# Where the tensor engine waits for the turned rows behind the two norms, and where the sample queries are summed

## The chip, the cores and the metric

One core of one Trainium2 chip runs the whole kernel. The metric is the device time of one execution in microseconds (us). The kernel before takes 1320.03 us, the median of three runs (1319.01 to 1320.47). Its five engines run by themselves and meet only at semaphores: the tensor engine (PE, with its weight loads as PEld), the vector engine (DVE), the scalar engine (ACT), GpSimd (POOL) and SyncE (SP), which here only issues transfers.

## The reference, cut to what matters

One decoder layer is computed for 256 prompt tokens and 8 sample tokens that share one set of weights, all in float32:

```
x = LN(alpha*x + mixed @ w_out)                       # first norm
x = LN(alpha*x + memory_attention(x, mem_k, mem_v))   # second norm
x = LN(alpha*x + moe_ffn(x))                          # last norm

memory_attention: q = x @ w_q; probs = softmax(q k / 16); (probs v) @ w_o
moe_ffn:          logits = x @ w_router + b_router, the best 4 of 32 experts per token,
                  clamped SwiGLU with w_gate_up (1024 x 2048) and w_down (1024 x 1024)
```

`mixed` comes from a gated convolution and a dilated attention, which lie ahead of the part that changes.

## The kernel before, in words

The activations lie turned in SBUF as `xT`: 128 channels on the partitions, 8 chunks of channels (`DC`), and 264 columns, the 256 prompt tokens and then the 8 sample tokens. Weights and caches of the first stages come through `ring`, twelve slots of 1 MB that SyncE fills in the order of `stream()`, each as soon as `reader_done` says that its last reader is through. Behind them SyncE loads the experts' weights (`unit_load`, L610) into the same slots and four more, 2 MB at a time; it runs ahead of the tensor engine until every slot is full and then waits in `unit_read` for the tensor engine to have read one.

A norm (`layer_norm`, L1819 on the tensor engine, L1240 on the vector engine, L883 on the scalar engine) works on rows. The tensor engine turns `xT` back into two blocks of 128 token rows (L1825, 16 transposes into PSUM), the vector engine takes mean and variance (L1224), the scalar engine writes the normalised rows to `xh` (L892), and the tensor engine turns them again, chunk by chunk: chunks 0 to 3 into banks 2 to 5 (L1832), then chunks 4 to 7 into the same banks (L1839). Each chunk is copied to `xT` with gain and bias, even chunks by the scalar engine (L896, `s_lt_out`), odd ones by the vector engine (L1252, `s_lt_odd`). Ahead of chunk c of 4 to 7 the tensor engine waits for the copy of chunk c-4, which lies in its bank (L1837). At its end it waits for all eight copies (L1841, L1842).

Behind the first norm comes the query projection of the memory attention, `dense_half("wmq", i, ...)` for i of 0 to 3 (L1892, matmuls at L1611): even i takes chunks 0 to 3 of `xT`, odd i chunks 4 to 7; tiles 0 to 3 write banks 0 to 3. The sample tokens' queries are made apart: while the statistics of the first norm are taken, `sample_queries` (L1844) multiplies in four lanes of 32 partitions into banks 6 and 7, the vector engine copies these to `part_s` (L1248) ahead of its odd chunks, and `sum_sample_queries` (L1856) adds the lanes by a matmul with `pick_s`. That sum runs behind the first tile of `wmq` 0. From it the vector engine makes `qs_nat` (L1346), GpSimd sends it to memory (L759) and spreads it over the partitions (L725, `mqb`), and with that the vector engine takes six of the eight key scores (L1147), then its part of the prompt's memory attention (L1354), with the last two key scores between.

Behind the second norm comes the router (L1938, eight matmuls, one per chunk of `xT`, into bank 0), then rows and routing on all engines, the gather of the experts' tokens (L1975) and the loop over the experts: gate and up (L2003), scatter of the result before (L2061), down (L2043).

In the trace a float32 matmul of L1611, L1852, L1860 and L1938 has two records, a transpose has one.

Of the kernel before, what the change touches and what calls it, by code (L numbers as in the profile page):

```python
# [27 lines left out]
DC = D // P  # L28
NP_ = 256
# [115 lines left out]
def decoder_layer(nc, x_prompt, x_sample, mem_prompt, cache_win_k, cache_win_v, state_conv, cache_mem_k,  # L145
# [4 lines left out]
    with ctx:  # L150
        def sem(name):
            return ctx.enter_context(nc.semaphore(name))
# [31 lines left out]
        def view(a, *dims):  # L184
            n = int(np.prod(dims))
            v = arena[:, a:a + n] if a < ARENA else late[:, a - ARENA:a - ARENA + n]
            if len(dims) == 2:
                return v.rearrange("p (a b) -> p a b", a=dims[0])
            if len(dims) == 3:
                return v.rearrange("p (a b c) -> p a b c", a=dims[0], b=dims[1])  # L190
            return v
# [19 lines left out]
        xT = view(a_xT, DC, T)  # L211
# [200 lines left out]
        s_lt_out = sem("s_lt_out")  # L412
        s_lt_odd = sem("s_lt_odd")
# [49 lines left out]
        def arrived(eng, key):  # L463
            n = AT[key]
            if key[0] in ("qb", "mqb"):
                if key[0] == "qb":
                    eng.wait_ge(s_spread[key[1]], 16)
                else:
                    eng.wait_ge(s_mq[key[1]], 16)
                return  # L470
            eng.wait_ge(landed[n % RING], landed_at(n))
# [4 lines left out]
        def quarters(key):  # L476
            return slot(key).rearrange("p (k n) -> p k n", k=4)
# [307 lines left out]
        def _(act):  # L785
# [146 lines left out]
            for t, (_, n) in enumerate(TCH):  # L932
                act.wait_ge(s_x2, t + 1)
                b = (4, 6, 2)[t]
                if t == 0:
                    act.wait_ge(s_xz, 1)
                nc.scalar.copy(by_unit(x3[:, t, 0, :] if t < 2 else xs3[0:n, :]),
                               every_second(psf[0:n, 512 * b:512 * b + D])).then_inc(s_x1, 1)
            for t, (_, n) in enumerate(TCH):
                act.wait_ge(s_xr, t + 1)  # L940
                nc.scalar.copy(x3[:, t, 1, :] if t < 2 else mid_s[0:n, :],
                               rest[:, t, :] if t < 2 else rest_s[0:n, :]).then_inc(s_x2b, 1)
# [601 lines left out]
        def _(pe):  # L1544
# [53 lines left out]
            def dense_half(what, i, tiles, behind=None):  # L1598

                arrived(pe, (what, i))  # L1600
                w = quarters((what, i))
                count = len(tiles)
                n0 = TILE0[what] + count * (i // 2)
                for j in range(count):
                    n = n0 + j
                    if i % 2 == 0 and n >= 4:
                        pe.wait_ge(s_dn_out, n - 3)
                    out, lhs, rhs = tiles[j]
                    for k in range(4):
                        kk = 4 * (i % 2) + k  # L1610
                        ins = mm(out(n), lhs(w, k, kk), rhs(w, k, kk), start=(kk == 0), stop=(kk == 7))  # L1611
                    if i % 2:
                        ins.then_inc(s_dn, 1)
                    if i % 2 == 0 and j == count - 1:
                        ins.then_inc(s_half, 1)
                    if behind and j in behind:
                        behind[j]()

            def columns(x, width=T):

                return [(lambda n: ps[:, n % 4, 0:width],
                         lambda w, k, kk, j=j: w[:, k, P * j:P * j + P],
                         lambda w, k, kk: x[:, kk, 0:width]) for j in range(4)]
# [195 lines left out]
            def layer_norm(k, meanwhile=None):  # L1819

                pe.wait_ge(s_dn_out, 40 if k == 0 else 56)
                for t in range(2):
                    b = ROWB[t]
                    for c in range(DC):
                        ins = tp(psf[:, 512 * b + P * c:512 * b + P * c + P], xT[:, c, P * t:P * t + P], ident)  # L1825
                    ins.then_inc(s_ln, 1)
                if meanwhile:
                    meanwhile()
                for t in range(2):
                    pe.wait_ge(s_xh, 2 * k + t + 1)  # L1830
                    for c in range(4):
                        ins = tp(ps[:, 2 + c, P * t:P * t + P], xh[:, t, P * c:P * c + P], ident)  # L1832
                        if t == 1:
                            ins.then_inc(s_lt, 1)
                for c in range(4, DC):

                    pe.wait_ge(s_lt_odd if c % 2 else s_lt_out, 4 * k + (c - 4) // 2 + 1)  # L1837
                    for t in range(2):
                        ins = tp(ps[:, 2 + c % 4, P * t:P * t + P], xh[:, t, P * c:P * c + P], ident)  # L1839
                    ins.then_inc(s_lt, 1)  # L1840
                pe.wait_ge(s_lt_out, 4 * k + 4)  # L1841
                pe.wait_ge(s_lt_odd, 4 * k + 4)  # L1842

            def sample_queries():  # L1844

# [10 lines left out]
            def sum_sample_queries():  # L1856

                pe.wait_ge(s_mqs_out, 2)
                for half in range(2):
                    ins = mm(ps[0:NS, 6 + half, :], pick_s, part_s[:, 512 * half:512 * half + 512], start=True,  # L1860
                             stop=True)
                ins.then_inc(s_nat, 1)
# [19 lines left out]
            def means_then_keys():  # L1882
# [5 lines left out]
                                                2: lambda: sample_squares(0)})  # L1888
            pe.wait_ge(s_mkT_out, 4)
            layer_norm(0, sample_queries)  # L1890
            for i in range(4):
                dense_half("wmq", i, columns(xT, NP_), {0: sum_sample_queries} if i == 0 else None)  # L1892
            pe.wait_ge(s_dn_out, 48)
            for h in range(H, H + MH + 2):
                j = h - H
# [34 lines left out]
            dense_half("wmo", 2, out_columns, {1: lambda: sample_dense(1, "wmo"), 3: lambda: sample_columns(1)})  # L1930
            dense_half("wmo", 3, out_columns, {0: lambda: sample_means(1), 2: lambda: sample_squares(1)})
            layer_norm(1)

            pe.wait_ge(s_xs, 2)
            pe.wait_ge(s_late, 16)
            for c in range(DC):
                ins = mm(ps[0:NX, 0, 0:T], wr[:, c, :], xT[:, c, :], start=(c == 0), stop=(c == 7))  # L1938
            ins.then_inc(s_rt, 1)

# [212 lines left out]
```

## Time and profile before

| what | value |
|---|---|
| median of three runs | 1320.03 us (1319.01 to 1320.47) |
| the profiled execution, its own time | 1318.35 us |
| its span | 1316.6 us |
| mean granted clock of TensorE in it | 0.984 of full |
| busy: PE / DVE / ACT / POOL | 1225.2 / 375.5 / 202.3 / 39.0 us |
| transfers | 485.08 MB, 368 GB/s over the span |

Starts are counted from the start of the span; the 1.75 us between span and time lie around it. The profile gives the granted clock in parts of 2.4 GHz, so 0.50 is the lower level of 1.2 GHz.

### The profile page before, as it was taken

The numbers are of one execution on the slowest core, as the hardware profiler recorded it, in microseconds if no ns is written. First come the engines' busy times: TensorE is split into PE (matmuls) and PEld (weight loads), VectorE is DVE, ScalarE is ACT, GpSimd is POOL, SyncE is SP. The second block draws the span as 40 slices with busy tenths as digits, with TensorE's granted clock in tenths as the row PEclk, the third lists the DMA queues.
The fourth block names the chain that finished last, engine by engine and source line by source line (L and its number), as shares of the span: only waits on it lengthen the run. The fifth ranks groups of instructions, "written<-read, shape, count | busy, mean of one in ns | idle before, by whom it ended". The sixth has DMA issues, their size and how long they took to land.

```text
span 1316.6 us, 16323 instructions
## 1 busy us (share of the span) xinstructions
PE 1225.2 (93%) x6536; PEld 579.1 (44%) x6536; DVE 375.5 (29%) x921; ACT 202.3 (15%) x334; POOL 39.0 (3%) x62
## 2 busy tenths in 40 slices
PE   7999999989879999999999898989899898989996
PEld 6994456676543343343333233333323233333332
DVE  3646542471353122121121302122020202112123
ACT  4442320121130110100101010110101011010101
POOL 2201000000010000000000000000000000000001
PEclk8999999999889999999999999999999999999998
DMA  9985687387939999999999999999999999999994
GB/s 327 251 271 183 200 252 275 128 328 292 408 136 407 426 427 427 427 428 430 427 427 428 428 426 431 427 427 429 427 425 431 427 427 429 427 425 430 425 426 171
DMA packets 62628, 485.08 MB, mean 368 GB/s; under 512 B 6176, under 2 KB 6516, under 8 KB 34336
## 3 DMA queue, kind: packets, MB, share of 16 engines
q1 hardware_dynamic: 58720, 469.46, 87.7%
q0 software_dynamic: 3872, 15.12, 3.6%
q8 instruction: 25, 0.41, 0.1%
q14 instruction: 11, 0.09, 0.0%
HBM read 479.40 MB, written 5.17 MB: 368 GB/s over the span
## 4 chain that ended last, share of the span: by engine, by line
PE 62%; DMA 31%; DVE 4%; ACT 1%; SPq 1%; issue 1%; DVEq 0%; ACTq 0%
PE ps L2003 27%; DMA ring<-in_w_gate_up_dram 15%; DMA late<-in_w_gate_up_dram 13%; PE ps L1611 10%; PE ps L2061 6%; PE ps L1644 5%; PE ps L2043 5%; DMA ring<-in_cache_mem_v_dram 1%; PE ps L1975 1%; PE ps L1778 1%; PE ps L2069 1%; DMA ring<-in_w_out_dram 1%; DMA ring<-in_w_in_dram 1%; PE ps L1796 1%; DVE arena L1224 1%
## 5 line engine op out<-in xcount | busy, mean ns | idle before, releaser
L2003 PE MATMUL ps<-ring,arena 128*64 128x512 f32 x1536 | 360.0, 600 | 13.8 <-DMA ring<-in_w_gate_up_dram 13.8
L1513 DVE TENSOR_TENSOR arena<-arena,ps 128x264 f32<-128x264 f32 x128 | 55.1, 431 | 574.3 <-PE ps L2061 574.3
L2003 PEld LDWEIGHTS ps<-ring,arena 128*64 128x64 f32 x1536 | 98.8, 136 | 199.2 <-issue 160.6
L2043 PE MATMUL ps<-ring,arena 128*64 128x512 f32 x768 | 171.3, 595 | 12.4 <-DMA ring<-in_w_down_dram 12.4
L2043 PEld LDWEIGHTS ps<-ring,arena 128*64 128x64 f32 x768 | 53.7, 137 | 116.3 <-issue 104.0
L957 ACT ACTIVATE arena<-arena 128x512 f32<-128x512 f32 x32 | 20.2, 632 | 470.6 <-DVE arena L1496 470.6
L2061 PE MATMUL ps<-arena 128*128 128x264 f32 x256 | 91.2, 438 | 0.0
L1611 PE MATMUL ps<-arena,ring 128*128 128x256 f32 x384 | 88.8, 386 | 2.2 <-DMA ring<-in_w_out_dram 0.8
L2003 PE MATMUL ps<-late,arena 128*64 128x512 f32 x384 | 90.0, 596 | 0.0
L2061 PEld LDWEIGHTS ps<-arena 128*128 128x128 f32 x256 | 38.1, 188 | 103.9 <-issue 103.9
L1644 PE MATMUL ps<-x_split,w_split 128*128 128x264 f32 x384 | 73.9, 293 | 7.4 <-DVE arena L1001 5.2
L1611 PEld LDWEIGHTS ps<-arena,ring 128*128 128x128 f32 x384 | 72.3, 192 | 15.9 <-issue 3.1
L1644 PEld LDWEIGHTS ps<-x_split,w_split 128*128 128x128 f32 x384 | 61.9, 196 | 8.0 <-DVE x_split L997 5.3
L1975 PE MATMUL ps<-arena 128*128 128x128 bf16 x768 | 54.8, 223 | 8.2 <-DVE arena L1476 8.2
L1611 PE MATMUL ps<-ring,arena 128*128 128x512 f32 x128 | 57.0, 598 | 0.0
L1644 PE MATMUL ps<-x_split,ring_split 128*128 128x264 f32 x192 | 55.9, 291 | 0.0
L1975 PEld LDWEIGHTS ps<-arena 128*128 128x128 bf16 x768 | 51.9, 101 | 8.4 <-issue 8.3
L2003 PE MATMUL ps<-arena 96*64 96x512 bf16 (+1 forms) x256 | 50.7, 495 | 4.0 <-DMA late<-in_w_gate_up_dram 3.1
L1496 DVE TENSOR_SCALAR arena<-ps 128x512 f32<-128x512 f32 x32 | 22.2, 693 | 111.8 <-PE ps L2003 111.3
L959 ACT COPY arena<-ps 128x512 f32<-128x512 f32 x32 | 18.8, 587 | 221.2 <-PE ps L2030 221.2
L2043 PE MATMUL ps<-late,arena 128*64 128x512 f32 x192 | 44.2, 595 | 6.2 <-DMA late<-in_w_down_dram 6.2
L2003 PEld LDWEIGHTS ps<-late,arena 128*64 128x64 f32 x384 | 25.8, 136 | 45.2 <-issue 42.2
(301 smaller groups left out, 980.4 us busy)
## 6 DMA issues: line engine op xcount, KB each, us to landing
ring<-in_w_gate_up_dram SPq DMA_DIRECT2D x96, 2048.0 KB, 33.8
ring<-in_w_down_dram SPq DMA_DIRECT2D x48, 2048.0 KB, 34.4
late<-in_w_gate_up_dram SPq DMA_DIRECT2D x16, 2048.0 KB, 33.8
arena<-in_w_gate_up_dram SPq DMA_DIRECT2D x16, 1024.0 KB, 31.7
late<-in_w_gate_up_dram SPq DMA_DIRECT2D x16, 1024.0 KB, 34.2
late<-in_w_down_dram SPq DMA_DIRECT2D x8, 2048.0 KB, 35.3
ring<-in_w_in_dram SPq DMA_DIRECT2D x12, 1024.0 KB, 16.4
ring<-in_cache_mem_k_dram SPq DMA_DIRECT2D x8, 1024.0 KB, 6.1
```

The lines of the kernel that those rows point to most:

```text
L957: nc.scalar.activation(sg_, g2, ACT.Sigmoid, scale=1.702).then_inc(e_sig, 1)
L959: nc.scalar.copy(actT, ps[:, 2, :].rearrange("p (q n) -> p q n", q=4)).then_inc(e_at_out, 1)
L1224: nc.vector.bn_stats(stats[0:n, t, 6 * j:6 * j + 6], ps[0:n, bank + j, :]).then_inc(dve_own, 1)
L1496: nc.vector.tensor_scalar(g2, ps[:, b, :], 7.0, None, ALU.min).then_inc(e_g2, 1)
L1513: nc.vector.tensor_tensor(xT[:, c, :], xT[:, c, :], ps[:, 2 + c % 2, 0:T], ALU.add).then_inc(e_y_out, 1)
L1611: ins = mm(out(n), lhs(w, k, kk), rhs(w, k, kk), start=(kk == 0), stop=(kk == 7))
L1644: ins = mm(ps[:, n % 4, 0:T], w[:, cols], x[kk], start=(kk == 0 and m == 0), stop=(kk == 7 and m == 2))
L1778: ins = mm(out, w, v, start=(t == 0), stop=(t == terms[-1]))
L1975: mm(out, x3[:, t, k, P * c:P * c + P], Sel[:, t].rearrange("p a s -> p (a s)"), start=(t == 0 and k == 0), stop=False)
L2003: ins = mm(ps[64 * j:64 * j + 64, 6 * a + gu, :], x, w[:, D * gu + 512 * j:D * gu + 512 * j + 512], start=(c < 0), stop=(c == 7), skip_gro ...
L2043: ins = mm(ps[64 * j:64 * j + 64, 4 + half, :], x, w[:, kk, 512 * half:512 * half + 512], start=(m == 0), stop=(m == 7), skip_group_check= ...
L2061: mm(ps[:, 2 + c % 2, 0:T], yb[:, half, P * (c % 4):P * (c % 4) + P], SelT[:, half, :], start=True, stop=True).then_inc(e_y, 1)
```

## The change

Four edits, all in the tensor engine's program. The two waits for all eight copies at the end of `layer_norm` go. `norm_turned(k, c)` waits for the copy of one chunk of norm k. Behind the first norm the sum of the sample queries' lanes runs ahead of the first tile of `wmq`, and the waits for chunks 4 to 7 stand behind the second tile of `wmq` 0 (`rest_turned`). Behind the second norm each router matmul waits for its own chunk.

```diff
                     ins.then_inc(s_lt, 1)
-                pe.wait_ge(s_lt_out, 4 * k + 4)
-                pe.wait_ge(s_lt_odd, 4 * k + 4)
+
+            def norm_turned(k, c):
+
+                pe.wait_ge(s_lt_odd if c % 2 else s_lt_out, 4 * k + c // 2 + 1)
+
+            def rest_turned():
+
+                for c in range(4, DC):
+                    norm_turned(0, c)
...
             layer_norm(0, sample_queries)
+            sum_sample_queries()
             for i in range(4):
-                dense_half("wmq", i, columns(xT, NP_), {0: sum_sample_queries} if i == 0 else None)
+                dense_half("wmq", i, columns(xT, NP_), {1: rest_turned} if i == 0 else None)
...
             for c in range(DC):
+                norm_turned(1, c)
                 ins = mm(ps[0:NX, 0, 0:T], wr[:, c, :], xT[:, c, :], start=(c == 0), stop=(c == 7))
```

## Rows read from the trace of the kernel before

**Rows 1.** Windows: us, busy time (instructions) per engine, granted clock, DMA share, GB/s.

```profile
370.00:380.00 10.00, 3.66 (x35) 3.69 (x36) 8.81 (x19) 3.66 (x4) 3.41 (x2) 0.55 0.01 2
...
560.00:624.00 64.00, 64.00 (x330) 23.64 (x328) 12.73 (x28) 5.75 (x7) 0.00 (x0) 1.00 1.01 428
...
1000.00:1247.00 247.00, 230.24 (x1186) 83.92 (x1184) 44.95 (x92) 24.95 (x30) 0.00 (x0) 1.00 1.01 427
```

**Rows 2.** Timeline of SyncE's queue, 225 to 420 us: start, length, instructions.

```profile
327.37 20.23 SPq L626 DMA_DIRECT2D ring<-in_w_gate_up_dram  x6
387.23 0.33 SPq L626 DMA_DIRECT2D late<-in_w_down_dram  x1
```

**Rows 3.** Timeline behind the first norm: start, length, instructions, idle time before and its releaser.

```profile
244.31 1.29 DVE L1248 COPY arena<-ps 128x512 f32<-128x512 f32 x2 [0.16 <-PE ps L1852]
...
246.43 1.11 PE L1839 MATMUL ps<-arena 128*128 128x128 f32 x8 [0.33 <-ACT arena L896]
247.13 1.00 DVE L1252 TENSOR_SCALAR arena<-ps,arena 128x256 f32<-128x256 f32 x2 [0.21 <-PE ps L1839]
...
248.23 1.97 PE L1611 MATMUL ps<-arena,ring 128*128 128x256 f32 x8 [0.69 <-ACT arena L896]
...
250.13 1.89 PE L1860 MATMUL ps<-arena 128*8 128x512 f32 x4
```

**Rows 4.** The same timeline from 252 us: projection, key scores, start of the memory attention.

```profile
251.94 26.17 PE L1611 MATMUL ps<-arena,ring 128*128 128x256 f32 x120
252.05 1.21 DVE L1346 TENSOR_SCALAR arena<-ps 8x1024 f32<-8x1024 f32 x1 [3.92 <-PE ps L1860]
...
261.07 0.42 DVE L1147 CUSTOM_DVE_ANT_0 ring<-ring 128x256 f32<-128x256 f32 x1 [7.81 <-DMA ring<-scratch_mq]
...
277.69 0.07 DVE L1147 DVE_READ_ACCUMULATOR2_ANT arena<- 128x1 f32 x1
...
280.62 0.69 DVE L1354 TENSOR_REDUCE arena<-ps 128x2 f32<-128x512 f32 x1 [2.86 <-PE ps L1903]
```

**Rows 5.** Timeline of the queue and the tensor engine where the memory values load.

```profile
278.14 0.37 SPq L608 DMA_DIRECT2D ring<-in_cache_mem_k_dram  x1
...
315.67 3.62 PE L1778 MATMUL ps<-ring,late 128*32 128x512 f32 x26 [0.40 <-DMA ring<-in_cache_mem_v_dram]
```

**Rows 6.** Timeline behind the second norm.

```profile
356.02 0.42 PE L1839 MATMUL ps<-arena 128*128 128x128 f32 x1
...
356.48 0.54 DVE L1252 TENSOR_SCALAR arena<-ps,arena 128x256 f32<-128x256 f32 x1 [0.31 <-PE ps L1839]
...
357.10 0.18 PEld L1938 LDWEIGHTS ps<-arena 128*32 128x32 f32 x2 [1.06 <-ACT arena L896]
357.13 5.50 PE L1938 MATMUL ps<-arena 128*32 128x264 f32 x16 [0.69 <-ACT arena L896]
...
360.62 1.51 PEld L1938 LDWEIGHTS ps<-arena 128*32 128x32 f32 x7 [0.26 <-issue]
```

**Rows 7.** Windows of one microsecond, columns as in rows 1: the clock's turns.

```profile
353.00:354.00 1.00, 0.51 (x4) 0.42 (x4) 0.04 (x1) 0.58 (x2) 0.00 (x0) 0.95 0.93 377
...
360.00:361.00 1.00, 1.00 (x4) 0.44 (x3) 0.00 (x0) 0.00 (x0) 0.00 (x0) 0.64 1.04 438
...
370.00:371.00 1.00, 0.00 (x0) 0.00 (x0) 1.00 (x2) 0.27 (x1) 1.00 (x1) 0.98 0.00 0
...
381.00:382.00 1.00, 1.00 (x16) 0.88 (x14) 0.00 (x0) 0.02 (x1) 0.00 (x0) 0.90 0.00 0
```

**Rows 8.** Timeline of the tensor engine: the gather and the first expert.

```profile
376.34 0.80 PE L1975 MATMUL ps<-arena 128*128 128x128 bf16 x6 [8.20 <-DVE arena L1476]
...
383.58 3.61 PE L2003 MATMUL ps<-late,arena 128*64 128x512 f32 x16
```

**Rows 9.** The chain that ended last, 238 us on: start, length, what.

```profile
238.74 1.08 PE ps L1825 x8
```

## The prediction, made before the change was run

> **What bounds the kernel now.** I read the windows first. From 560 us to 1247 us the transfers are busy for a share of 1.01 and move 427 to 428 GB/s; up to 624 us the tensor engine never pauses, behind that it does, 230.24 us busy out of 247 [rows 1]. So the experts' part ends when its weights have come. In front of it lies a hole: between 370 and 380 us the share is 0.01 [rows 1]. SyncE's queue says why. It issues six gate-and-up loads up to 347.6 us (327.37 + 20.23) and the next load only at 387.23 us [rows 2], when the first expert's matmuls, which begin at 383 us [rows 8], have read a slot. All slots are full in between. Whatever lets the tensor engine reach its first expert earlier lets this stream restart earlier, and the stream from there to the end is as long as before: such a gain reaches the end one to one. The question is therefore what the change saves on the way to 387.23 us, and whether it survives that way.
>
> Then I read the timeline at the two places. Behind the first norm the last eight transposes end at 247.54 us and the first dense matmul starts at 248.23, after 0.69 us of idle time [rows 3]. Behind the second norm the last transpose ends at 356.44 us and the router starts at 357.13, again after 0.69 us [rows 6]. In both the last thing awaited is the vector engine's copy of chunk 7 (end 248.13 and 357.02).
>
> **Behind the first norm.** The waits go and the lane sum comes first. It needs `part_s`, copied by 245.60 us (244.31 + 1.29) [rows 3], 1.7 us before it can start, so it starts behind the last transpose. The eight transposes from 246.43 last 1.11 us, and a matmul starts while the one ahead of it still drains: the first record of the sum can start some 0.14 us (1.11 / 8) before their end, at about 247.4. It holds the engine 1.81 us (from 250.13 to 251.94 [rows 3, 4]). The first dense tile then starts at 247.4 + 1.81 = 249.2 us; before, tile and sum together were through at 251.94, and without the 1.90 us of the tile (248.23 to 250.13) the matching start is 250.04. Gain: 0.83 us. Bounds: 0.69 us (the idle time alone) and 0.90 us (idle time between weight loads, a figure that includes overlap); I take 0.83. Chunks 0 to 3, which tiles 0 and 1 read, have been awaited by the transposes of chunks 4 to 7. The rest stands behind tile 1, at about 249.2 + 3.8 = 253 us, five microseconds after the last copy (248.13): it waits for nothing.
>
> The sum also ends 2.7 us earlier (249.2 for 251.94), and with it `qs_nat`, the transfer of it and the first key score, 261.07 us now [rows 4]. No gain comes of that: the six key scores end at 277.76 us, and the vector engine then idles 2.86 us until the tensor engine's first scores [rows 4]. They only widen this idle time. The next loads in SyncE's queue don't start sooner either: the last memory keys are issued at 278.14 us [rows 5], at the end of the projection (251.94 + 26.17 = 278.11), and everything stands behind them in order. Were the cover gone, the key scores would have 2.86 us to be late by.
>
> Does the 0.83 us survive up to the second norm? The tensor engine's work up to 278.1 us has no gap (120 records in 26.17 us, 0.218 each [rows 4]), so the issue at 278.14 moves with it. From there 13 transfers of 1 MB (the last keys, eight memory values, four of w_mem_o) keep the DMA engines full; the last lands as the tensor engine waits 0.40 us for it at 315.67 [rows 5]. A stream that starts 0.83 earlier and is full ends 0.83 earlier. Bounds: 0 if something fixed in time stood in the way, for which I see no row; 0.83. I take 0.83.
>
> **Behind the second norm.** The last transpose starts at 356.02 us and lasts 0.42; a follower can start about halfway through it, and the copies of chunks 0 to 3 have been awaited by then, so the router can start at 356.25, 0.88 us earlier than 357.13 [rows 6]. A chunk takes two records, 0.88 us at the lower clock; chunk 4 is wanted at 359.8 and chunk 7 at 362.4 (with the clock full, at 358.0 and 359.3), and the last copy is there at 357.02: no wait holds. Gain at the start: 0.88 us, bounds 0.69 and 1.06 (the two idle figures of the rows); I take 0.88.
>
> **The clock.** The granted clock is at half (1.2 GHz) from 353.9 us, after the tensor engine had been idle for most of the statistics, and full again from 360.7 us, after the transposes and 3.5 us of router [rows 7]. Eight records of the router ran at half clock, 0.44 us apart, and eight at full, about 0.22 [rows 6]: 5.43 us in all (357.13 to 362.56). If the return stays at 360.7 while the work lies 1.71 us earlier (start at 355.42), 5.3 us run at half clock, 12 records, and four at full, 0.9 us: the router ends at 361.6, a gain of 0.95 us. If the return moves with the work, the gain is 1.71. The clock's turns between executions need not stand at the same places; over several runs I expect on average what moves with the work, and take 1.71. The same holds at the gather, where the clock is at half from 371.0 to 381.2 us [rows 7].
>
> **The added waits.** Four stand in the dense stream and eight in the router. The eight transposes of chunks 4 to 7 have a wait ahead of each pair and take 1.11 us [rows 3]; eight of the rows' transposes with none take 1.08 [rows 9]. A satisfied wait costs at most 0.03/4, under 0.01 us. 
>
> **Sum.** 0.83 + 0.88 = 1.71 us. The profiled execution would go from 1318.35 to 1316.64 us; it lay 1.68 under the median of the three runs, and from the median 1320.03 the change leads to 1318.3 us (0.13% less).
>
> **The rivals.**
>
> *The clock comes back early.* With the 0.69 us of idle time gone, the tensor engine works from the last transposes into the router without a gap. The router may then run at full clock from its start: 16 records at 0.22 are 3.5 us for 5.43, 1.9 more than 1.71, so 3.6 us in all: 1316.4. For it: the clock did return once the router ran without gaps. Against: it stayed at half through the transposes. Even a part of this is over 0.9 us.
>
> *The waits expose the weight loads.* A load of the router takes 0.18 us [rows 6]; eight exposed ones are 1.44 us and leave 0.27 us of the gain: 1319.8. Against it stand the two rows of eight transposes. The page named above is what this mechanism comes from. A gain of the first norm that is lost among the loads before 315.67 counts here too: 0.88 us or less is then left.
>
> *The half clock reaches into the experts.* The gather starts at 376.34 us and would start 1.7 earlier, still at half clock; the first expert's 16 records take 3.61 us at full clock [rows 8]. If the return at 381.2 us came later, each microsecond of work at half clock would cost half a microsecond. After 381.2 there are about 1.1 us without work (waiting for the gathered tokens' copy up to 383.13). So from 4.5 us later on, the loss (3.4 / 2 = 1.7) exceeds the gain; six microseconds later it is 2.45, 0.74 more than the gain: 1320.8. For it: at both places the half clock outlasted the idle time that brought it, by 7 and 5 us. Against: the work behind the idle time has fewer gaps than before, not more.
>
> *The change does nothing*, because another copy or the queue sets the start: the rows of both places name the copies alone. Part of the second rival.
>
> **How the numbers follow.** 0.65 for the forecast (its own range 1317.4 to 1319.1: a gain between 0.95 and 2.6 us), 0.18 for the early clock, 0.10 for the exposed loads or a lost gain, 0.07 for the late clock. About 0.2%, 2.6 us, is what a measurement of this kernel can tell from no change. Faster by more: most of the early clock and a twelfth of the forecast, 0.21. Slower by more: hardly any case gets there, 0.04. Between: 0.75. The range takes in the early clock up to 1316.2 and the late one up to 1320.6.
>
> **What would show it.** In the changed trace: the sum's matmuls directly behind the last transposes of the first norm, and the first dense tile 1.81 us behind their start; the first key score near 258.4 us and a longer idle time of the vector engine ahead of its first maximum; the last memory keys issued near 277.3; the router behind the last transpose with no idle time; the restart of the expert loads near 385.5 us; the transfers full from there. The prediction would be wrong if the restart did not move, if it moved by more than the two places give without the clock, or if the stream behind it were longer.

## The result, and the profile after

The changed kernel took 1314.35 us (median of five runs, 1313.05 to 1315.00) against 1319.22 us of the kernel before in the same rounds: ratio 0.9961, 95% interval 0.9946 to 0.9976. The forecast was 1318.3 us, with 1316.2 as its lower end. The change is faster, as forecast in sign, by more than the range allowed. Measured again beside 32 runs of the kernel before (median 1318.41), it took 1315.03 us (eight runs): ratio 0.9974 (0.9964 to 0.9984), 3.4 us. The forecast's 1.7 us would be a ratio of 0.9987, outside both intervals, of the second by 0.0003. I take the 3.4 us of the larger sample as the better estimate of the gain that has to be explained.

The timeline of the changed kernel behind the first norm and at its scores (start, length, instructions, idle time before and releaser), which answers to [rows 3, 4]:

```profile
244.97 1.11 PE L1839 MATMUL ps<-arena 128*128 128x128 f32 x8 [0.33 <-ACT arena L896]
245.67 1.00 DVE L1252 TENSOR_SCALAR arena<-ps,arena 128x256 f32<-128x256 f32 x2 [0.21 <-PE ps L1839]
246.01 1.89 PE L1867 MATMUL ps<-arena 128*8 128x512 f32 x4
247.94 1.21 DVE L1346 TENSOR_SCALAR arena<-ps 8x1024 f32<-8x1024 f32 x1 [1.27 <-PE ps L1867]
...
256.85 0.42 DVE L1147 CUSTOM_DVE_ANT_0 ring<-ring 128x256 f32<-128x256 f32 x1 [7.70 <-DMA ring<-scratch_mq]
...
278.24 0.69 DVE L1354 TENSOR_REDUCE arena<-ps 128x2 f32<-128x512 f32 x1 [4.70 <-PE ps L1911]
```

The sum (now L1867) starts 0.07 us before the transposes' end at 246.08, with no idle time. The first key score starts 4.2 us earlier than before (2.7 without the 1.5 us that lie ahead of the norm, see below), and the vector engine's idle time ahead of its first maximum has grown from 2.86 to 4.70 us: the early queries bring nothing by themselves.

Behind the second norm, and at SyncE's queue, answering to [rows 2, 6]:

```profile
353.11 1.06 PE L1839 MATMUL ps<-arena 128*128 128x128 f32 x4
354.10 4.47 PE L1947 MATMUL ps<-arena 128*32 128x264 f32 x16
...
382.67 0.33 SPq L626 DMA_DIRECT2D late<-in_w_down_dram  x1
```

The router (now L1947) follows the transposes without a pause, and it lasts 4.4 us up to its follower (354.10 to 358.51) where it lasted 5.4 [rows 6]. The restart of the expert loads moved by 4.56 us, from 387.23 to 382.67.

Windows of the changed kernel (us, busy times of PE, PEld, DVE, ACT, POOL, granted clock, share and GB/s of the transfers), answering to [rows 1, 7]:

```profile
355.00:356.00 1.00, 1.00 (x5) 0.49 (x4) 0.78 (x3) 0.00 (x0) 0.00 (x0) 0.71 1.02 430
...
376.00:377.00 1.00, 1.00 (x20) 1.00 (x19) 0.00 (x0) 0.00 (x0) 0.00 (x0) 0.97 0.00 0
...
1000.00:1247.00 247.00, 229.80 (x1184) 83.84 (x1182) 45.85 (x94) 24.00 (x29) 0.00 (x0) 1.00 1.01 427
```

The clock is full again from 355.6 us, 1.5 us into the router, where before it was 3.6 us into it; in the gather it comes back at 376.1, 3.8 us behind the gather's start at 372.29, where before it was 4.9 behind. The stream behind the restart is full, as before.

These two executions also differ where the programs don't: the norm's first transposes start at 237.28 us for 238.74. So one pair of traces doesn't settle the account. The table lists the stages of each kernel that was profiled, between starts on the tensor engine: T1, the first sample-value matmul (L1778), counted from the start of the span; N1, from the first transpose of the first norm to the last query projection; N2, from the first transpose of the second norm to the router; R, the router up to its follower; G, from the gather to the restart in SyncE's queue; E, from there to the end. What lies between (37.6, 69.0 and 13.8 us) varied by 0.2 us at most. In the names, `b_` is the kernel before and `a_` the changed one.

| kernel | T1 | N1 | N2 | R | G | E |
|---|---|---|---|---|---|---|
| before, first trace | 201.1 | 39.0 | 10.4 | 5.4 | 10.9 | 929.3 |
| b_again | 200.6 | 39.0 | 10.5 | 6.4 | 11.4 | 929.4 |
| b_x1 | 200.0 | 39.0 | 10.5 | 5.3 | 10.8 | 929.6 |
| b_x2 | 200.2 | 39.0 | 10.5 | 5.3 | 10.8 | 929.0 |
| b_eight_waits | 200.8 | 39.0 | 10.5 | 5.7 | 11.0 | 929.5 |
| norm0_only | 199.6 | 38.1 | 10.5 | 3.7 | 11.4 | 929.4 |
| b_pause_filled | 200.7 | 39.0 | 10.5 | 3.7 | 11.4 | 929.9 |
| norm1_only | 200.1 | 39.0 | 9.6 | 4.1 | 10.2 | 930.1 |
| changed, first trace | 199.7 | 38.1 | 9.8 | 4.4 | 10.4 | 929.9 |
| a_again | 200.1 | 38.1 | 9.6 | 4.1 | 10.2 | 930.1 |
| a_x1 | 200.8 | 38.1 | 9.6 | 4.1 | 10.3 | 929.4 |
| sum_behind | 199.4 | 38.1 | 9.8 | 4.4 | 10.4 | 929.8 |
| b_awake | 198.7 | 39.0 | 9.5 | 3.7 | 9.9 | 929.6 |
| a_awake | 199.7 | 38.1 | 8.8 | 3.7 | 10.9 | 929.8 |
| b_awake_gather | 201.6 | 39.0 | 9.5 | 3.7 | 8.6 | 929.8 |
| a_awake_gather | 199.5 | 38.1 | 8.8 | 3.7 | 8.7 | 929.7 |
| a_awake_gather2 | 199.8 | 38.1 | 8.8 | 3.7 | 8.6 | 928.7 |
| a_many_waits | 199.4 | 38.1 | 8.8 | 3.8 | 8.6 | 929.5 |

### The profile page after: what moved, and what is told of

Its sections match the earlier page's. It is cut to its first block, busy times and chain, and to the rows that moved or that the text cites. A ratio compares the mean times of both kernels' runs of the same rounds, so it can differ in the third digit from the quotient of the medians.

```text
span 1312.5 us, 16323 instructions
## 1 busy us (share of the span) xinstructions
PE 1222.8 (93%) x6536; PEld 577.5 (44%) x6536; DVE 375.5 (29%) x921; ACT 202.3 (15%) x334; POOL 39.0 (3%) x62
## 4 chain that ended last, share of the span: by engine, by line
PE 63%; DMA 30%; DVE 4%; ACT 1%; SPq 1%; issue 1%; DVEq 0%; ACTq 0%
PE ps L2012 27%; DMA ring<-in_w_gate_up_dram 16%; DMA late<-in_w_gate_up_dram 13%; PE ps L1611 10%; PE ps L2070 6%; PE ps L1644 5%; PE ps L2052 5%; DMA ring<-in_cache_mem_v_dram 1%; PE ps L1984 1%; PE ps L1778 1%; PE ps L2078 1%; DMA ring<-in_w_in_dram 1%; PE ps L1796 1%; DVE arena L1224 1%; PE ps L2039 1%
## 5 line engine op out<-in xcount | busy, mean ns | idle before, releaser
L2012 PE MATMUL ps<-ring,arena 128*64 128x512 f32 x1536 | 360.0, 600 | 13.8 <-DMA ring<-in_w_gate_up_dram 13.8
L2070 PEld LDWEIGHTS ps<-arena 128*128 128x128 f32 x256 | 38.1, 188 | 103.9 <-issue 103.9
L1611 PEld LDWEIGHTS ps<-arena,ring 128*128 128x128 f32 x384 | 71.2, 189 | 13.7 <-issue 3.1
## 6 DMA issues: line engine op xcount, KB each, us to landing
ring<-in_w_in_dram SPq DMA_DIRECT2D x12, 1024.0 KB, 16.2
```

Source lines behind the costliest of these rows:

```text
L2012: ins = mm(ps[64 * j:64 * j + 64, 6 * a + gu, :], x, w[:, D * gu + 512 * j:D * gu + 512 * j + 512], start=(c < 0), stop=(c == 7), skip_gro ...
L2070: mm(ps[:, 2 + c % 2, 0:T], yb[:, half, P * (c % 4):P * (c % 4) + P], SelT[:, half, :], start=True, stop=True).then_inc(e_y, 1)
```

## The experiments

My first theory after the result, theory A: the pauses are worth what the forecast said; the rest is the clock, which the pause of the second norm held down longer, and some of the 4.9 us is chance of the executions. The rival to it: the program decides where the clock turns, and the 4.9 us are all the change's.

**Both kernels again (b_again, a_again).** No edit.

> The kernel before, unchanged. In the first profile of it the granted clock fell to half at 189.9 us, around a wait for the first w_out weights, and stayed there for 3.6 us; the profile of the changed kernel has no such fall, although both programs are the same up to the first norm. Theory 1 (the places where the clock turns shift between executions, and belong to no program): the fall at 190 us may be absent here, the router may take anything from 3.5 to 7 us, the ratio is 1.000. Theory 2 (the program decides where the clock turns): the fall at 190 us is here again, the router takes 5.4 us again, the ratio is 1.000.

> The changed kernel, unchanged. Theory 1 (the clock's turns shift between executions): the lead of 4.9 us was partly chance; the ratio is about 0.998 (1.7 to 3 us), and the fall at 190 us may be there. Theory 2 (the program decides): ratio 0.9963 again, no fall at 190 us, the router 4.4 us long again.

b_again: 1318.72 us, ratio 1.000 (0.9989 to 1.0011); the clock did not fall at 190 us, and the router took 6.4 us. a_again: 1315.03 us, ratio 0.9974; no fall at 190 us, router 4.1 us. The unchanged kernel's 32 runs reach from 1315.48 to 1320.04, so the three runs that the forecast started from (median 1320.03) had been a sample from the upper end. The clock's turns differ between two executions of one program: theory 1 of the expectation holds.

**One norm at a time (norm0_only, norm1_only).** The changed kernel with the shared waits put back at one of the two places:

```diff
# norm0_only
             layer_norm(1)
+            pe.wait_ge(s_lt_out, 8)
+            pe.wait_ge(s_lt_odd, 8)
...
-                norm_turned(1, c)
# norm1_only
             layer_norm(0, sample_queries)
-            sum_sample_queries()
+            pe.wait_ge(s_lt_out, 4)
+            pe.wait_ge(s_lt_odd, 4)
             for i in range(4):
-                dense_half("wmq", i, columns(xT, NP_), {1: rest_turned} if i == 0 else None)
+                dense_half("wmq", i, columns(xT, NP_), {0: sum_sample_queries} if i == 0 else None)
```

> The edits behind the first norm alone; behind the second the tensor engine waits for all copies as before. The first norm's part measured 0.93 us between the two traces (2.39 us at the last query tile less 1.46 us that was there ahead of the norm). Theory 1: 0.9 us faster, ratio 0.9993. Theory 2, with the clock's fall at 190 us a matter of the whole program: 0.9 or 3.5 us faster.

> The edits behind the second norm alone. Between the two traces this part measured 0.62 us up to the router's start and 1.02 us inside the router (4.41 for 5.43 us), and 0.51 us more at the gather, all three with the clock in them. Theory 1 (on average the work moves by 0.9 and the clock adds something because the tensor engine no longer pauses between the last transposes and the router): 1.5 to 2.2 us faster, ratio 0.9986. Rival (the pause alone, the clock adds nothing): 0.9 us faster, ratio 0.9993.

norm0_only: 1316.80 us, ratio 0.9992 (0.9983 to 1.0000), which is 1.1 us for an expected 0.9, but the interval reaches no gain at all; what shows the gain of the first norm is N1, 38.1 us for 39.0. norm1_only: 1316.46 us, ratio 0.9987 (0.9978 to 0.9995), 1.7 us. Its interval holds both 0.9 and 2.2 us, so the time alone doesn't part theory A from the pause alone; its trace has N2 0.85 us shorter and the router at 4.1.

**The order of sum and tile (sum_behind).** The changed kernel, with the sum where it was:

```diff
-            sum_sample_queries()
             for i in range(4):
-                dense_half("wmq", i, columns(xT, NP_), {1: rest_turned} if i == 0 else None)
+                dense_half("wmq", i, columns(xT, NP_), {0: sum_sample_queries, 1: rest_turned} if i == 0 else None)
```

> The changed kernel with the lane sum behind the first query tile, where it was, and all the chunk waits as in the change. The first tile reads only chunks 0 to 3, whose copies the last transposes have awaited, and writes bank 0; so the tile can follow the transposes by itself. I expect the same time as the changed kernel (the order of two pieces that both need not wait decides nothing), ratio 0.9975 to the kernel before. Rival (the sum is what fills the pause): 0.7 to 0.9 us slower than the changed kernel.

1314.58 us, ratio 0.9977 (0.9966 to 0.9988), N1 38.1 us: the same as the change. The tensor engine behind the first norm in this kernel:

```profile
244.67 1.11 PE L1839 MATMUL ps<-arena 128*128 128x128 f32 x8 [0.33 <-ACT arena L896]
245.61 1.89 PE L1611 MATMUL ps<-arena,ring 128*128 128x256 f32 x8
247.44 1.89 PE L1867 MATMUL ps<-arena 128*8 128x512 f32 x4
```

The tile fills the pause as well as the sum did. What the change brings behind the first norm comes from the waits' place, not from the order.

**The clock held up (b_awake, a_awake).** Either kernel with 16 filling matmuls in the second norm. `stay_awake(n, out)` multiplies the identity matrix `ident` by itself n times; the results go to bank 7, which nobody reads there, so all that they do is keep the tensor engine at work:

```diff
                         if t == 1:
                             ins.then_inc(s_lt, 1)
+                    if k == 1 and t == 0:
+                        stay_awake(4, ps[:, 7, 0:P])
...
-            layer_norm(1)
+            layer_norm(1, lambda: stay_awake(12, ps[:, 7, 0:P]))
```

> The kernel before with 16 idle-filling matmuls in the second norm (12 while the statistics are taken, 4 between the two blocks of rows, into bank 7, which nobody reads). Theory A (what went past the two pauses is the clock: over the traces the router took 5.5 and 6.4 us in the kernel before, 4.4 and 4.1 in the changed one): the granted clock stays full through the second norm, the router takes 3.6 us, and the kernel is 1.9 to 2.8 us faster than before, ratio 0.9982. Rival (the router is quicker for want of the shared wait, whatever the clock): router 5.4 us, ratio 1.000.

> The changed kernel with the same 16 fillers. Theory A: with the clock full in both, what is left between this kernel and b_awake is the two pauses alone, 0.93 us behind the first norm and 0.7 to 0.9 behind the second, so 1.7 us, with a router of 3.6 us in both; against the kernel before ratio 0.9970. Rival: the same 3.4 us as without fillers lie between the two.

b_awake: 1313.23 us, ratio 0.9958 (0.9945 to 0.9972). The router takes 3.7 us in a kernel that has the shared waits: its length is a matter of the clock and not of the waits. The gain, 5.3 us, is twice what I expected; N2 was also 0.9 us shorter, since the transposes ran at full clock too, and its trace happened to have a G of 9.9. a_awake: 1312.97 us, ratio 0.9954, and 0.26 us faster than b_awake where I expected 1.7. The stages have the pauses all the same, N1 38.1 for 39.0 and N2 8.8 for 9.5; but T1, G and E were each longer in a_awake's trace, by 0.9, 1.0 and 0.3 us. So G's clock had to go from the comparison as well.

**The clock held up to the end (b_awake_gather, a_awake_gather, a_awake_gather2).** 34 fillers more ahead of the gather:

```diff
+            stay_awake(34, ps[:, 0, 384:512])
             pe.wait_ge(s_xr, 3)
```

> The changed kernel with the 16 fillers and 34 more in the idle time ahead of the gather, where the clock stood at half in every trace. The gather's 56 records take 5.4 to 6.0 us now and would take 3.3 at full clock: 2.1 us or more beyond a_awake, so 1312.7 or less against 1318.4, ratio 0.9955. If the fillers run over the arrival of the gather's data, they delay it by what they run over, at most 0.3 us.

> The kernel before with 16 fillers in the second norm and 34 ahead of the gather, so that the clock is full from the second norm to the end. Theory A: the two pauses are all that is left between this and the next kernel, 0.93 + 0.7 us; less 0.3 that the changed kernels' stream lost behind its restart, so 1.3 us slower than the next; ratio to the kernel before 0.9955. Rival (the pauses behind the second norm are worth nothing to the end, as the 0.26 us between b_awake and a_awake hint): within 0.3 us of the next.

> The changed kernel with all 50 fillers once more, as the partner of the one before it: 1311.7 us again, ratio 0.9945, router 3.6 us, no half clock from the second norm on.

b_awake_gather: 1313.01 us, ratio 0.9963 (0.9949 to 0.9976). The changed kernel with the same fillers: 1311.75 us (a_awake_gather, 1309.24 to 1313.25) and 1310.18 us (a_awake_gather2, 1309.72 to 1310.38), ratios 0.9945 (0.9932 to 0.9959) and 0.9942 (0.9928 to 0.9955). G fell to 8.6 or 8.7 us in all three, and from the second norm on no half clock is left, as in these windows, the first of b_awake_gather:

```profile
347.00:374.00 27.00, 25.00 (x200) 21.34 (x200) 19.62 (x55) 12.38 (x16) 5.83 (x5) 1.00 0.76 297
```

and the second of a_awake_gather2:

```profile
345.00:371.00 26.00, 24.72 (x201) 21.12 (x200) 19.72 (x55) 12.37 (x16) 5.28 (x4) 1.00 0.76 294
```

In this pair all that differs on the way from N1 to G is the two pauses: 0.9 in N1 and 0.8 in N2, 1.7 us together, no more. The times don't tell it so sharply. Those of the pair that ran together differ by 2.83 us, where I expected 1.3, and those of b_awake and a_awake by 0.26, where I expected 1.7; with five runs of each, the medians scatter by as much as what is looked for. The rival (nothing of the pauses reaches the end) has the 2.83 us against it, and the fact that no later stage gives the 1.7 us back; from the times of two pairs that differ so much alone it would be open. The changed kernel with all fillers is the fastest of all that ran here, 7 to 8 us under the kernel before.

**The pause filled, and nothing else (b_pause_filled).** This tests theory A by the time. The kernel before, with two fillers in the 0.69 us pause of the second norm:

```diff
+                if k == 1:
+                    stay_awake(2, ps[:, 7, 0:P])
                 pe.wait_ge(s_lt_out, 4 * k + 4)
```

> The kernel before with two filling matmuls (bank 7, read by nobody) ahead of the shared waits of the second norm, in its 0.69 us pause alone: the router can start no earlier, but the tensor engine has no pause. Theory A (the pause delays the clock's return; in the kernel before the router took 5.5 and 6.4 us, in the changed one 4.1 to 4.4): the router starts as before, 10.3 to 10.6 us behind the norm's start, and takes 4.4 us or less; over the runs 1 to 1.7 us faster than the kernel before, ratio 0.999. Rival (chance alone gave the short routers of the changed kernel): ratio 1.000 and routers between 3.7 and 6.4 us.

1316.37 us, ratio 0.9988 (0.9979 to 0.9997): 1.6 us faster by the ratio, with 0.4 to 2.8 as its interval, although no piece of work is allowed to start earlier. Its tensor engine and its clock:

```profile
354.33 1.97 PE L1839 MATMUL ps<-arena 128*128 128x128 f32 x8
356.09 0.76 PE L1596 MATMUL ps<-arena 128*128 128x128 f32 x4
356.98 3.73 PE L1940 MATMUL ps<-arena 128*32 128x264 f32 x16
...
353.00:354.00 1.00, 0.81 (x4) 0.72 (x4) 0.08 (x1) 0.43 (x2) 0.00 (x0) 0.50 0.98 365
...
356.00:357.00 1.00, 0.87 (x7) 0.70 (x6) 0.69 (x4) 0.47 (x1) 0.00 (x0) 0.80 0.92 365
357.00:358.00 1.00, 1.00 (x5) 0.53 (x6) 0.78 (x4) 0.00 (x0) 0.00 (x0) 1.00 0.93 393
```

The clock had fallen at 353.0 us and was back at 356.4, ahead of the router at 356.98, which ran in 3.7 us. N2 is 10.5 us as in the kernel before, so no work moved forward and what was gained can only be the clock's. The time is the evidence here, and its interval only just leaves out no gain. The trace is of the slowest of the 11 runs (1317.47 us), and by itself it doesn't show that the fillers brought the clock back: norm0_only, which has the pause and no fillers, had its clock back before the router too (354.5 us, router at 354.89). The comparison by the place of the clock's fall, below, is the stronger one.

**Are satisfied waits free? (a_many_waits).** a_awake_gather with seven more waits ahead of each router chunk:

```diff
                 norm_turned(1, c)
+                for _ in range(7):
+                    pe.wait_ge(s_xs, 2)
```

> The changed kernel with all 50 fillers and seven more waits, all long satisfied, ahead of each of the eight router chunks (56 in all). If satisfied waits cost nothing, the router takes 3.6 us and the time is that of a_awake_gather2. If they keep weight loads from going ahead (my second rival, 0.18 us a chunk at half clock, about 0.1 at full), the router takes up to 4.4 us. If a wait costs time on the sequencer, the router grows with their number.

1310.72 us, ratio 0.9947 (0.9933 to 0.9960). Its router, between the transposes and the rows behind:

```profile
352.88 3.83 PE L1951 MATMUL ps<-arena 128*32 128x264 f32 x16
356.64 1.09 PE L1958 MATMUL ps<-arena 128*128 128x128 f32 x8
```

and that of a_awake_gather2:

```profile
353.42 3.76 PE L1949 MATMUL ps<-arena 128*32 128x264 f32 x16
357.11 1.09 PE L1956 MATMUL ps<-arena 128*128 128x128 f32 x8
```

3.76 us from start to start with 64 waits, 3.69 with eight: 56 waits cost 0.07 us. The statement of the Trainium skill (page "TensorE: Matmul & The Clock Gate", section "Back-to-back issue gap") that loads and matmuls are pipelined through a window of 64 instructions is not at odds with this; what I had feared from it, that waits expose the weight loads, did not happen in this router.

**Is the head chance? (b_x1, b_x2, a_x1, b_eight_waits).** Up to then every trace with an edit of the change had T1 at 199.4 to 200.1 us, and four of five without had it at 200.6 or later. Three more traces of the two kernels, and the kernel before with as many instructions as the changed one:

```diff
             for c in range(DC):
+                pe.wait_ge(s_xs, 2)
                 ins = mm(ps[0:NX, 0, 0:T], wr[:, c, :], xT[:, c, :], start=(c == 0), stop=(c == 7))
```

> The kernel before once more, for its trace. If the head's difference is chance: the first sample-value matmul at 199.4 to 200.6 us with a wait for w_out under 0.5 us in at least one of the two. If it belongs to the program: 200.5 or later and a wait of 0.6 us or more in both (one of five had neither). Router by theory A (the pause delays the clock's return): 3.7 to 7 us long, by where the clock turns; on average over 5.

> The kernel before a fourth time, as b_x1: chance puts the first sample-value matmul of one of the two at 200.4 us or earlier, the program puts both at 200.5 us or later. Router by theory A 3.7 to 7 us long.

> The changed kernel once more, for its trace. Chance: anything from 199.4 to 201.6 us at the first sample-value matmul. The program: 199.4 to 200.1 with a w_out wait under 0.5 us. Router by theory A between 3.6 and 4.5 us.

> The kernel before with one satisfied wait ahead of each router matmul (the shared waits stay), so that it has as many instructions as the changed one. If the head hangs on the instructions behind it: 199.4 to 200.1 us and a w_out wait under 0.5 us, as in the edited kernels. If it is chance: as b_x1. The router as in the kernel before, 3.7 to 7 us.

The kernel before had T1 at 200.0 and 200.2 us (one run each: 1317.25 and 1316.94), the changed one at 200.8 (1314.50), b_eight_waits at 200.8 (1318.73). The waits for w_out were under 0.3 us in b_x1 and b_x2 and 0.86 in a_x1. So neither kernel keeps to its side of the split, and the programs are the same up to there: I count the 1.46 us that the first pair of traces shows ahead of the first norm as no gain of the change. That is not shown to the last tenth. Over all traces T1 has a mean of 200.5 us in the eight without an edit of the change (198.7 to 201.6) and 199.8 in the ten with one (199.4 to 200.8), and a small difference of the means can't be ruled out.

b_x2 and a_x1 happen to have the clock fall at nearly the same place, and show the mechanism side by side. The kernel before (b_x2), tensor engine and windows:

```profile
353.66 1.97 PE L1839 MATMUL ps<-arena 128*128 128x128 f32 x8
356.31 5.32 PE L1938 MATMUL ps<-arena 128*32 128x264 f32 x16 [0.69 <-ACT arena L896]
...
352.00:353.00 1.00, 0.40 (x2) 0.40 (x3) 0.00 (x0) 0.55 (x1) 0.00 (x0) 0.86 0.97 393
...
356.00:357.00 1.00, 0.69 (x2) 0.36 (x3) 0.94 (x5) 0.00 (x0) 0.00 (x0) 0.50 1.08 434
...
359.00:360.00 1.00, 1.00 (x5) 0.48 (x4) 0.00 (x0) 0.00 (x0) 0.00 (x0) 0.72 0.92 389
...
380.00:381.00 1.00, 1.00 (x16) 0.79 (x14) 0.00 (x0) 0.11 (x1) 0.00 (x0) 0.98 0.00 0
```

The changed kernel (a_x1), the same:

```profile
353.29 1.97 PE L1839 MATMUL ps<-arena 128*128 128x128 f32 x8 [0.20 <-ACT arena L896]
355.19 4.20 PE L1947 MATMUL ps<-arena 128*32 128x264 f32 x16
...
352.00:353.00 1.00, 0.69 (x4) 0.42 (x4) 0.22 (x1) 0.58 (x2) 0.00 (x0) 0.85 0.99 389
...
356.00:357.00 1.00, 1.00 (x6) 0.47 (x5) 0.78 (x4) 0.00 (x0) 0.00 (x0) 0.95 0.94 393
...
376.00:377.00 1.00, 1.00 (x16) 1.00 (x14) 0.00 (x0) 0.00 (x0) 0.00 (x0) 0.71 0.00 0
```

In both the clock falls at 352.7 us. Without the pause it is full again at 356.1, with it at 359.6, so the router takes 4.1 us for 5.3. In the gather it is full again at 376.6 for 380.0, and G is 10.3 us for 10.8.

One pair could be luck, so I set all traces without added fillers side by side, and b_pause_filled. Times are counted from the first transpose of the second norm; the pause, where there is one, lies between 9.7 and 10.5 us.

| kernel | shared wait | clock falls | clock is back | router |
|---|---|---|---|---|
| before, first trace | yes | 7.2 | 14.0 | 5.4 |
| b_x1 | yes | 6.9 | 13.7 | 5.3 |
| b_x2 | yes | 6.9 | 13.7 | 5.3 |
| norm0_only | yes | 6.8 | 10.2 | 3.7 |
| a_again | no | 7.0 | 10.4 | 4.1 |
| norm1_only | no | 7.1 | 10.5 | 4.1 |
| a_x1 | no | 7.1 | 10.5 | 4.1 |
| b_eight_waits | yes | 4.4 | 14.6 | 5.7 |
| changed, first trace | no | 4.4 | 11.3 | 4.4 |
| sum_behind | no | 4.4 | 11.3 | 4.4 |
| b_again | yes | 6.0 | 16.2 | 6.4 |
| b_pause_filled | yes, filled | 6.5 | 10.0 | 3.7 |

For the three at 4.4 us, the windows of the changed kernel's first trace and of b_eight_waits show the falls, and the last line the return in b_eight_waits:

```profile
348.00:349.00 1.00, 0.00 (x0) 0.00 (x0) 0.93 (x4) 0.91 (x1) 0.00 (x0) 0.88 0.91 340
...
350.00:351.00 1.00, 0.00 (x0) 0.00 (x0) 0.95 (x3) 0.79 (x1) 0.00 (x0) 0.92 0.88 356
...
361.00:362.00 1.00, 1.00 (x6) 0.53 (x5) 0.00 (x0) 0.00 (x0) 0.00 (x0) 0.96 1.06 451
```

Where the clock fell at the same place, it came back 3.1 to 3.6 us later with the pause than without: around 7 us in three traces against three, at 4.4 us in one against two. The exception is norm0_only: there the clock came back at 10.2 us, in the middle of the pause, and the router ran at full clock. Its windows at the fall and at the return:

```profile
351.00:352.00 1.00, 0.90 (x4) 0.71 (x4) 0.17 (x1) 0.43 (x2) 0.00 (x0) 0.57 0.99 393
...
354.00:355.00 1.00, 0.31 (x2) 0.14 (x2) 0.76 (x4) 0.38 (x1) 0.00 (x0) 0.73 1.00 385
```

So what the pause costs hangs on where the clock happens to fall, and the number to plan with is a mean.

## Why the prediction was wrong, by its own steps

*What bounds the kernel, and that a gain reaches the end one to one.* Nearly right. The restart moved as far as the work ahead of it, and the stream behind stayed full. E was 929.0 to 929.6 us (mean 929.4) in the five traces of the kernel before with its waits, b_eight_waits among them, and 929.4 to 930.1 (mean 929.9) in the three of the changed kernel, norm1_only and sum_behind: 0.5 us seem to be given back there. Over all 18 traces the means of those without and with an edit of the change are only 0.15 us apart, so this may be chance; it is open.

*Behind the first norm, 0.83 us.* Right, a little too small: N1 shrank by 0.93 us in every trace with the edit of the first norm, just over the upper bound of 0.90. In the first pair 0.75 us of it lie ahead of the first dense tile, and the rest in the tiles. The reason given, that the sum fills the pause, was right about the pause; sum_behind shows that the tile would have filled it too. The earlier key scores only lengthened an idle time, as said, and the gain survived up to the second norm (69.0 us in between, within 0.2, in all traces).

*Behind the second norm, 0.88 us.* Right: N2 went from 10.47 us (mean of five) to 9.68, 0.79 less.

*The added waits, 0.* Right: 0.07 us for 56.

*The clock.* This step failed. It counted the router's and the gather's half clock as something that moves with the work on average, and so as 0. It had the pause only as time in which nothing ran; the pause is also what kept the clock from coming back. In the kernel before with its waits the router took 5.3 to 6.4 us (mean of five 5.61; 5.29 with norm0_only, where the clock came back in the pause), in the changed kernel, norm1_only and sum_behind 4.1 to 4.4 (mean of five 4.22): 1.1 us with, 1.4 us without that trace. That this is the pause's doing is shown by the traces in which the clock fell at the same place, and b_pause_filled's time agrees. G was 10.8 to 11.4 us before (mean 11.0) and 10.2 to 10.4 behind (mean 10.3), 0.7 us: there the clock came back 3.4 to 3.8 us behind the gather's start, before 4.7 us behind it or later. What causes this second part is open. An early return in the router is not enough for it: norm0_only and b_pause_filled have one, and G is 11.4 us in both; with no half clock in the second norm at all, G was 9.9 us in b_awake and 10.9 in a_awake.

The account, from the means of five traces on either side: 0.93 + 0.79 + 1.39 + 0.69 - 0.49 = 3.3 us, or 3.1 with norm0_only among those with the wait, against 3.4 us measured. The two clock terms, 1.1 to 1.4 and 0.7, are what the forecast had at nothing. The rival "the clock comes back early" had the right mechanism in the router, with a chance of 0.18; its text said that the idle time's removal could bring the clock back. That its 3.6 us lie near the measured 3.4 is in part luck: it let the router run at full clock from its start, 1.9 us, where the half clock still reached 0.8 to 1.5 us into it and 1.1 to 1.4 were gained, and it had no term for the gather. Its reason against, that the clock stayed at half through the transposes, was read from one trace, in which the clock fell while they ran and the pause followed; in norm0_only it was back before the router began.

*The starting point.* Forecast and range were counted from 1320.03 us, the median of three runs. The 60 further runs beside the experiments, in three groups, had medians of 1318.1 to 1318.6. Counted from 1318.4, the forecast would have been 1316.7 us and the range 1314.6 to 1319.0, with the 1315.03 us of the larger sample inside it and the 1314.35 of the first outside. So the start made the number look worse; the 3.4 us of gain for 1.7 remain. The range's width of 4.4 us, worked out from one program's mechanisms, had hardly any room for the spread of the executions themselves (4.6 us over 32 runs).

## What to carry to other kernels

A pause of the tensor engine can cost more than its length if it lies in the work behind which the clock would come back: here 0.69 us of pause cost on average 1.1 to 1.4 us more in the router behind it, and nothing more in the one trace where the clock came back during the pause. So price the place of a pause, not only its length, and if the wait can't go, put a filler of matmuls into it (b_pause_filled got 1.6 us from two, between 0.4 and 2.8); ahead of a gather or router that starts behind a long idle time, fillers are worth trying (here 3 to 5 us in the changed kernel). A wait for all chunks could become a wait per chunk for next to nothing here: 56 satisfied waits cost 0.07 us.

## What was not expected of the hardware

The same program's clock turns at other places in each execution: R from 5.3 to 6.4 us and T1 from 200.0 to 201.1 us in four traces of one kernel. How much of the spread of the times comes from that is not shown: with no half clock from the second norm on, five runs of one kernel lay within 0.7 us (a_awake_gather2) and five of the same kernel in another group within 4.0 us (a_awake_gather). The 16 fillers of the second norm shortened even its transposes, N2 from 10.47 to 9.5 us. And the forecast had read the transposes as work that leaves the clock at half, but in norm0_only the clock fell at 351.1 us and was back at 354.5, ahead of the router at 354.89, and between the two the tensor engine had run nothing but transposes.
